# A buffer for each of the four down-bias blocks of a mixture-of-experts stage

### What does this kernel compute?

```python
def moe_ffn(h, w_router, b_router, w_gate_up, b_gate_up, w_down, b_down):
    ...
    top_val, top_e = lax.top_k(logits, MOE_TOPK)
    gate = jax.nn.softmax(top_val, axis=-1)
    ...
    def run_block(args):
        tok, g, e = args
        xb = x_pad[tok]
        hu = xb @ w_gate_up[e] + b_gate_up[e]
        y = clamped_swiglu(hu) @ w_down[e] + b_down[e]
        return y * g[:, None].astype(y.dtype)

    ys = lax.map(run_block, (row_tok.reshape(n_blocks, R), row_gate.reshape(n_blocks, R), blk_e))
    out = jnp.zeros((N + 1, D), ys.dtype).at[row_tok].add(ys.reshape(n_rows, D))
    return out[:N].reshape(B, S, D)
```

### Which lines change?

Each base block gets a buffer of its own: blocks 0 and 1 keep `ybuf`, blocks 2 and 3 get `base_rows0` and `base_rows1` at 156 and 160 KB of each partition, which is where `aT_hi` and `aT_lo` lie later. Each has its own semaphore. ScalarE copies a block out without waiting for an add, and GpSimd issues the four adds without waiting for one another. In exchange, in step 1, ScalarE waits for the add of block 2 before it first writes `aT_hi`, and VectorE for that of block 3 before `aT_lo`. `gate_cols` moves from 158 KB to 17 KB, since the new buffers cover its old place.

```diff
--- before.py
+++ after.py
@@ -1123,7 +1123,7 @@
     down_raw = sb("down_raw", [P, D], 12)
     down_parts = sb("down_parts", [P, D], 196, F32R)
     gate_rows = sb("gate_rows", [P, NT, 2, 2, NE], 156)
-    gate_cols = sb("gate_cols", [P, S], 158, F32R)
+    gate_cols = sb("gate_cols", [P, S], 17, F32R)
     row_index = sb("row_index", [P, NT], 3, I32)
     ffn_gain = sb("ffn_gain", [P, D], 124)
     square = sb("ffn_square", [P, D], 128)
@@ -1167,6 +1167,7 @@
     sg = sb("sg", [P, D], 164)
     lin = sb("lin", [P, D], 168)
     ybuf = [sb(f"ybuf{i}", [P, D], 4 + 4 * i) for i in range(2)]
+    base_rows_of = ybuf + [sb(f"base_rows{i}", [P, D], 156 + 4 * i) for i in range(2)]
     glu = sb("glu", [P, D], 12)
     act_rows = sb("act_rows", [P, D], 200)
     pick = [sb(f"pick{i}", [2 * NE, P], 204 + 0.5 * i, F32R) for i in range(2)]
@@ -1200,7 +1201,7 @@
     down_hi_made, down_parts_made = sem("down_hi_made"), sem("down_parts_made")
     gate_rows_made, gate_cols_made, gate_cols_out = sem("gate_rows_made"), sem("gate_cols_made"), sem("gate_cols_out")
     base_made, base_out = sem("base_made"), sem("base_out")
-    base_stored = [sem(f"base_stored{i}") for i in range(2)]
+    base_stored = [sem(f"base_stored{i}") for i in range(NT)]
 
     MORE = SLOTS - 1
     RING = 4
@@ -1399,11 +1400,10 @@
         pl.wait_ge(moe_consts, 9)
         for t in range(NT):
             pl.wait_ge(base_out, t + 1)
-            if t >= 1:
-                pl.wait_ge(base_stored[(t - 1) % 2], 16 * ((t + 1) // 2))
-            pl.indirect_dma_start(out_rows, bass.IndirectOffsetOnAxis(row_index[:, t:t + 1], 0), ybuf[t % 2][:], None,
-                                  bounds_check=S - 1, oob_is_err=False, compute_op=ALU.add).then_inc(base_stored[t % 2], 16)
-        pl.wait_ge(base_stored[1], 32)
+            pl.indirect_dma_start(out_rows, bass.IndirectOffsetOnAxis(row_index[:, t:t + 1], 0), base_rows_of[t][:], None,
+                                  bounds_check=S - 1, oob_is_err=False, compute_op=ALU.add).then_inc(base_stored[t], 16)
+        for t in range(NT):
+            pl.wait_ge(base_stored[t], 16)
         store(0, 0)
         with pl.Fori(0, NE // 2 - 2) as pair:
             i = 2 * pair + 2
@@ -1671,7 +1671,7 @@
             if wait:
                 ac.wait_ge(y_stored[p], 8 * (e - p))
             else:
-                ac.wait_ge(base_stored[p], 32)
+                ac.wait_ge(base_stored[p], 16)
             ac.activation(ybuf[p][:], yb, ACT.Copy, scale=gate_col[p][:]).then_inc(y_out, 1)
 
         ac.wait_ge(mem["w_lo_made"], mem["n_units"])
@@ -1687,9 +1687,7 @@
 
         def base_copy(t):
             ac.wait_ge(base_made, t + 1)
-            if t >= 2:
-                ac.wait_ge(base_stored[t % 2], 16)
-            ac.activation(ybuf[t % 2][:], yb, ACT.Copy).then_inc(base_out, 1)
+            ac.activation(base_rows_of[t][:], yb, ACT.Copy).then_inc(base_out, 1)
 
         for m in range(AHEAD):
             base_copy(m)
@@ -1704,6 +1702,8 @@
                 if m == 3 and not (isinstance(s, int) and s == 1):
                     y_rows(s - 2, p, wait=not (isinstance(s, int) and s < 4))
                 if m == ACT_ROWS_AT:
+                    if isinstance(s, int) and s == 1:
+                        ac.wait_ge(base_stored[2], 16)
                     rows_hi(4 * s, aT_hi)
                 if m == X_ROWS_AT and not last:
                     rows_hi(4 * s + 2, xT_hi[1 - p])
@@ -1868,6 +1868,8 @@
         def whole_step(s, p, last=False):
             for m in range(AHEAD if isinstance(s, int) and s == 1 else 0, 11):
                 if m == ACT_ROWS_AT:
+                    if isinstance(s, int) and s == 1:
+                        ve.wait_ge(base_stored[3], 16)
                     rows_lo(4 * s, aT_lo, aT_hi)
                 if m == X_ROWS_AT and not last:
                     rows_lo(4 * s + 2, xT_lo[1 - p], xT_hi[1 - p])
```

### Where does the old version spend its time?

The page is one execution under the profiler, slowest core; times in us unless marked ns, Lnnn a source line. Parts: engine busy times, 40 slices in busy tenths (PEclk is TensorE's granted clock), DMA queues, the critical chain, the costliest instruction groups (busy, mean ns, idle before and its releaser), DMA issues. The chain is left out here.

```text
span 1818.9 us, 23521 instructions
## 1 busy us (share of the span) xinstructions
PE 1702.7 (94%) x8030; PEld 1342.2 (74%) x8030; DVE 1423.8 (78%) x1461; ACT 1119.4 (62%) x1124; POOL 218.0 (12%) x234
## 2 busy tenths in 40 slices
PE   5999887889999579999999999999999999999995
PEld 4658654448887568888888888888888888888884
DVE  3269676552344659999999999999999999999994
ACT  3443456552233257777777777777777777777773
POOL 0000000000000321111211121111112111211100
PEclk8999889689999589999999999999999999999998
DMA  6411300012344369999999999999999999999990
GB/s 214 132 36 52 100 1 25 1 54 88 107 142 177 146 218 364 377 366 353 372 374 353 366 371 373 359 364 372 372 358 367 369 359 364 375 369 358 357 372 16
DMA packets 107106, 468.10 MB, mean 257 GB/s; under 512 B 17563, under 2 KB 19803, under 8 KB 74220
## 3 DMA queue, kind: packets, MB, share of 16 engines
q1 hardware_dynamic: 93600, 442.54, 63.9%
q0 software_dynamic: 11344, 24.32, 5.3%
q10 hardware_dynamic: 2108, 0.53, 0.1%
HBM read 459.82 MB, written 23.11 MB: 266 GB/s over the span
## 5 line engine op out<-in xcount | busy, mean ns | idle before, releaser
L1834 DVE TENSOR_TENSOR lo<-raw,hi 128x2048 fp32r<-128x2048 f32 x384 | 868.5, 2294 | 54.4 <-ACT hi L1656 52.2
L1656 ACT ACTIVATE hi<-raw 128x2048 fp32r<-128x2048 f32 x384 | 732.6, 1918 | 160.0 <-PE bank L1447 158.4
L1445 PE MATMUL bank<-hi,xT_hi 128*128 128x512 f32 x1024 | 406.3, 397 | 7.0 <-DVE xT_lo L1839 4.5
L1447 PE MATMUL bank<-hi,xT_lo 128*128 128x512 f32 x1024 | 400.9, 392 | 0.0
L1446 PE MATMUL bank<-lo,xT_hi 128*128 128x512 f32 x1024 | 400.3, 391 | 0.0
L1445 PEld LDWEIGHTS bank<-hi,xT_hi 128*128 128x128 f32 x1024 | 193.5, 189 | 45.8 <-DVE xT_lo L1839 4.9
L1447 PEld LDWEIGHTS bank<-hi,xT_lo 128*128 128x128 f32 x1024 | 193.1, 189 | 40.9
L1446 PEld LDWEIGHTS bank<-lo,xT_hi 128*128 128x128 f32 x1024 | 193.5, 189 | 38.3
L1445 PE MATMUL bank<-hi,aT_hi 128*128 128x512 f32 x512 | 203.9, 398 | 3.4 <-DVE aT_lo L1839 3.4
L1446 PE MATMUL bank<-lo,aT_hi 128*128 128x512 f32 x512 | 200.5, 392 | 0.0
L1447 PE MATMUL bank<-hi,aT_lo 128*128 128x512 f32 x512 | 200.3, 391 | 0.0
(11 more groups left out here) (282 smaller groups left out, 2055.3 us busy)
## 6 DMA issues: line engine op xcount, KB each, us to landing
raw<-w_gate_up SPq DMA_DIRECT2D x256, 1024.0 KB, 8.3
raw<-w_down SPq DMA_DIRECT2D x128, 1024.0 KB, 7.2
w_raw<-w_in SPq DMA_DIRECT2D x16, 1024.0 KB, 5.1
hankel<-vec_dram POOLq DMA_DIRECT2D x4, 1024.0 KB, 6.4
w_raw<-w_out SPq DMA_DIRECT2D x4, 1024.0 KB, 4.9
x_in<-x SPq DMA_DIRECT2D x4, 512.0 KB, 6.9
x<-x SPq DMA_DIRECT2D x1, 2048.0 KB, 7.7
w_raw<-w_branch_a SPq DMA_DIRECT2D x2, 1024.0 KB, 5.8
```

What stands on the lines that cost most here:

```text
L1445: te.matmul(out, a[0], b[0], start=first, stop=False)
L1447: return te.matmul(out, a[1], b[0], start=False, stop=last)
L1656: ac.activation(hi[k][:], raw[slot(s, p, m, RAW)][:], ACT.Copy).then_inc(unit_hi, 1)
L1834: ve.tensor_tensor(lo[k][:], raw[slot(s, p, m, RAW)][:], hi[k][:].bitcast(F32), ALU.subtract).then_inc(unit_lo, 1)
```

### What were the times without the change?

| | us |
|---|---|
| median of 3 runs | 1824.6 |
| lowest and highest | 1823.96, 1826.18 |
| profiled execution, its own time | 1820.84 |
| span of its trace | 1818.9 |

### Did it help?

Change in run time: -0.44%.

| | before | changed |
|---|---|---|
| median, us (11 runs each) | 1823.39 | 1813.59 |
| lowest and highest, us | 1819.51, 1826.18 | 1810.78, 1820.47 |
| ratio to before, 95% interval | | 0.9956 (0.9945 to 0.9967) |
| profiled execution, its own time, us | 1820.84 | 1813.59 |
| span of its trace, us | 1818.9 | 1811.7 |

The change makes the kernel faster by 0.44%, 8.0 us of 1824.6. The averages of the page hardly tell it: PE is busy for 1701.0 us against 1702.7, and the share is 94% in both. The place is seen in the stretches. The columns are those of the earlier trace rows; first one stretch of the kernel before, then four of the changed kernel.

What follows compares the result with a forecast made beforehand. The prediction took TensorE, held up by a buffer wait as the expert stage starts, as the bound: 9 to 9.5 us gained, 2 to 3 us taken back by new waits, 7 us net, 1817.6 us, range 1814 to 1825 us.

Steps and rivals of the forecast that it cites:

- What goes: Start of expert stage: 7.6 us TensorE idle less 0.3 us copy, six matmuls 0.2 us each, block 0.6 us; 9 to 9.5 us.
- Where the adds land: Behind the weight loads, data from 657 us, about 5.6 us per add: third add near 674 us, fourth near 679 us.
- What the new waits cost: Before the transposed rows: stall of about 4 us, less about 2 us lead of splits, takes back 2 to 3 us.
- worst case: Loads starve the adds, fourth lands near 690 us, splits and TensorE stall: 1827.5 us; slower was given 0.06.
- The clock: After the 7.61 us gap: lower-clock matmuls of 0.63 us give back about 0.2 us each; no new slow matmuls counted.
- That the gain reaches the end: From 720 us on TensorE is busy in every microsecond (80.00 of 80.00), so the first step's gain reaches the end.

### Why was the prediction right, and which two of its terms were not?

**The outcome and its cause.** Forecast were 1817.6 us, about 7 us less, with 0.72 for faster. Measured was a ratio of 0.9956 (0.9945 to 0.9967), which is 8.0 us and takes the 1824.6 us known then to 1816.6. The changed kernel's own median over 11 runs, 1813.59 us, lies 0.4 us below the lower end of the range, 1814; the kernel before also came out lower over 11 runs, at 1823.39 us. The main cause of the gain is the buffer: TensorE no longer stands for 7.61 us before the fourth bias block, while ScalarE waits for an add that still reads the buffer. In the traces, the time from ScalarE's first bias copy to the last matmuls of expert 0's gate and up product, which add its bias, falls from 20.43 to 10.92 us. Both halves of the change are needed for it. With the adds issued at once but two buffers only, the gap stayed at 7.80 us and the kernel at 1.0002 of the time before. With four buffers but the adds in turn, the gap was gone, and a longer one came later (10.83 us); that kernel took 1.0053 of the time before.

**What goes: right.** The prediction counted 7.6 us of idle less 0.3 us of copy, and 1.8 us for matmuls that no longer run at the lower clock, in all 9 to 9.5 us. Up to the last matmuls of expert 0's product the traces differ by 9.51 us.

**Where the adds land: right, by two errors that cancel.** The prediction had the third near 674 us and the fourth near 679 us, from the software queue's share of DMA time; the trace has 675.0 and 678.9. That agreement is partly luck. The price per add was too high: the last two landings are 3.9 us apart, where 5.6 us were assumed. And the assumed start was early: with data moving from 657 us on, the first add would have landed at 662.6 us, and it landed between 666.3 and 666.8. The Trainium skill, in "DMA: Bandwidth & Descriptors", section "Queues, rings and completion order", has each DMA engine take turns between its queues, packet by packet. The trace agrees in so far as all four adds came through while the DMA engines were full (a share of 0.91 to 1.06), and the loads did not hold the last one back to the 690 us of the worst case that the prediction named.

**What the new waits cost: wrong.** The prediction took a stall of about 4 us, of which TensorE would feel 2 to 3 us. VectorE did wait 3.07 us, but TensorE felt none of it. With those waits taken away and the same bytes moved (the last two adds read the first two buffers again, so the output is wrong for half the tokens), the stretch up to expert 0's rows was 52.34 us against 52.36. The term was mis-sized at the lead, the time by which the splits are ready before TensorE needs them: the prediction took about 2 us. Of the splits that were held up, TensorE needs first the first of three that begin at 680.14 us and take 6.69 us together. It was done at 680.14 + 2.23 = 682.4 us, and TensorE came to it at 683.80 us, with 1.4 us to spare. With the waits taken away the same split was done 4.0 us before TensorE came to it. Part of that lead was owed to the slow matmuls of the next paragraph.

**The clock: missed.** The prediction put this at nothing: it booked the slow matmuls of before as won back, and said only that the pause after expert 0's product stays. It does stay (2.49 us before, 2.50 us changed: TensorE waits there for VectorE to read expert 0's product), but before it was followed by matmuls of 0.39 us and now by matmuls of 0.63 us, at the lower of TensorE's two levels, 1.2 against 2.4 GHz. That costs 1.63 us from the end of expert 0's product to the first expert rows, 39.81 against 41.44 us; eight matmuls that start 0.43 us apart instead of 0.23 make up that difference. With the pause filled by 11 matmuls that nobody reads, the clock stayed at 1.00 and the stretch fell to 50.77 us, 1.59 us less. The Trainium skill says in "TensorE: Matmul & The Clock Gate", section "What's actually happening", that a hardware block sets the ratio of passed clock pulses by how busy the array has been of late. The run with the pause filled agrees. Why the same pause was not followed by slow matmuls in the kernel before stays open.

**How the sum came out.** 9.51 less 1.63 is 7.88 us in the traces. The prediction had 9 to 9.5 less 2 to 3. The size of the deduction was nearly right, for the wrong reason: it was the clock, not the stall. The two are also tied: with the pause filled, TensorE needed the held-up split at 681.50 us, and it was done at 678.94 + 2.23 = 681.2, with only 0.3 us to spare. VectorE then had no idle time in which to catch up, and at 702.83 us TensorE did stand 0.62 us for a split. At the end of the next product only 0.69 of the 1.59 us were left. So the slow matmuls of the changed kernel hid a cost of the late adds, which showed once they were gone. A kernel with the pause filled and without the new waits was not run, so how much of the other 0.9 us is VectorE's wait stays open.

**That the gain reaches the end: right.** From the first to the last copy of expert rows it is 1091.12 us before and 1091.19 us changed, with TensorE busy for all of it but the very end.

### What carries over to other kernels?

A buffer's wait is worth what TensorE stands for, not what ScalarE or GpSimd wait: one wait of 7.7 us was worth 9.5 us here with the clock, and halving the next, of 6.1 us, was worth nothing by itself. When new buffers borrow space that is used later, look for the first later writer and ask when the transfers will have landed by then; in this kernel issuing the adds at once rather than in turn is the difference between 0.9956 and 1.0053. When a long gap is taken out, look at what the short gaps beside it do to the clock afterwards, for the price of the long gap's slow matmuls may in part only move. And a cost that is hidden behind another one comes out when the other is removed: filling the pause gave back 1.59 us, and 0.9 of them were gone again some 24 us later.

### What did the runs show of the hardware that was not expected?

The same pause of TensorE, 2.49 or 2.50 us long, was followed by matmuls of 0.39 us in the kernel before and in that with two buffers and the adds at once, where a gap of 7.6 to 7.8 us, with slow matmuls behind it, had ended some 6 us before the pause began. In the three kernels that had the pause but not that gap (the changed one, that without the new waits and that with the adds in turn), slow matmuls began 0.5 to 1.0 us after the pause. The length of a pause alone did not tell whether the clock fell.

An add of 0.52 MB into DRAM took 6.1 us from issue to landing when no loads were running (the third of the kernel before, issued at 673.70 us, with a DMA share of 0.00 just before) and 16.1 us at most behind loads and three other adds. But four issued without waiting for one another had landed 678.9 - 654.1 = 25 us after the first issue, and in turn it took 693.3 - 654.4 = 39 us.
